# Modulation weight blocks of the attention stage: from slots of the weight ring to a buffer of their own

**Profile.** One profiled execution on the slowest core, in us unless ns is written; L12 is line 12 of the kernel. 1 busy time (PEld: TensorE's weight loads), 2 busy tenths in 40 slices (PEclk: granted clock), 3 DMA queues, 4 the chain that ended last, 5 costly groups with the idle time before them and its releaser, 6 DMA issues. The chain is left out here.

```text
span 2371.0 us, 26969 instructions
## 1 busy us (share of the span) xinstructions
PE 2281.1 (96%) x10635; PEld 1774.2 (75%) x10635; DVE 1038.6 (44%) x1949; ACT 491.9 (21%) x1139; POOL 690.3 (29%) x549
## 2 busy tenths in 40 slices
PE   6999988789999999999999999999999899999998
PEld 3454676567768888888888888886556678888887
DVE  4546975444325752135554423542623423112354
ACT  3101332223344000000210011112133431000002
POOL 0000000000010655564365555520010104555643
PEclk9999999889999999999999999999999999999999
DMA  9533334544332445223335432231122122232230
GB/s 331 174 134 104 111 107 146 171 151 106 93 99 71 143 142 178 61 74 98 107 115 170 143 95 70 77 107 35 36 75 72 36 71 71 72 107 60 74 98 36
DMA packets 255289, 250.18 MB, mean 106 GB/s; under 512 B 19874, under 2 KB 207420, under 8 KB 255036
## 3 DMA queue, kind: packets, MB, share of 16 engines
q1 hardware_dynamic: 254728, 248.30, 33.3%
q10 hardware_dynamic: 436, 0.15, 0.0%
HBM read 243.19 MB, written 4.19 MB: 104 GB/s over the span
## 5 line engine op out<-in xcount | busy, mean ns | idle before, releaser
L2000 POOL TENSOR_TENSOR w_sums<-ring 128x512 f32<-128x512 f32 x66 | 91.7, 1389 | 531.2 <-POOLq L1316 348.2
L2028 POOL TENSOR_TENSOR hidden<-rstd,h_act 128x256 f32<-128x256 f32 x66 | 53.8, 815 | 380.6 <-DVE h_act L2204 380.6
L2204 DVE TENSOR_TENSOR h_act<-ps,rstd 128x256 f32<-128x256 f32 x78 | 33.1, 424 | 238.5 <-PE ps L1902 141.9
L814 PE MATMUL ps<-h_act,ring 128*128 128x512 f32 (+1 forms) x288 | 128.4, 600 | 5.2 <-PEq L333 4.4
L1884 PE MATMUL ps<-h_sums,w_sums 128*128 128x256 f32 x528 | 127.4, 382 | 1.2 <-DVE h_sums L2140 0.7
L1896 PE MATMUL ps<-h_sums,w_sums 128*128 128x256 f32 x528 | 125.1, 380 | 2.5 <-DVE rstd L2176 2.5
L1902 PE MATMUL ps<-h_sums,ring 128*128 128x256 f32 x528 | 125.3, 380 | 1.4 <-DVE rstd L2183 1.4
L1850 PE MATMUL ps<-h_act,ring 128*128 128x256 f32 x528 | 125.4, 382 | 0.1
L1907 PE MATMUL ps<-h_act,w_sums 128*128 128x256 f32 x528 | 124.8, 379 | 0.0
L1890 PE MATMUL ps<-h_act,ring 128*128 128x256 f32 x528 | 124.8, 379 | 0.0
L1858 PE MATMUL ps<-h_act,ring 128*128 128x256 f32 x528 | 124.4, 380 | 0.0
(11 more groups left out here) (467 smaller groups left out, 4416.2 us busy)
## 6 DMA issues: line engine op xcount, KB each, us to landing
ring<-in_ffn_w_in SPq DMA_DIRECT2D x66, 1024.0 KB, 7.7
ring<-in_w_ada SPq DMA_DIRECT2D x12, 2048.0 KB, 10.0
ring<-in_w_mod SPq DMA_DIRECT2D x12, 2048.0 KB, 8.0
ring<-in_w_gate_up SPq DMA_DIRECT2D x22, 1024.0 KB, 8.3
ring<-in_ffn_w_out SPq DMA_DIRECT2D x32, 704.0 KB, 5.7
ring<-in_w_in SPq DMA_DIRECT2D x6, 2048.0 KB, 8.3
ring<-in_ffn_w_out SPq DMA_DIRECT2D x8, 1408.0 KB, 7.1
ring<-in_w_down SPq DMA_DIRECT2D x16, 704.0 KB, 5.9
```

What stands on the lines that cost most here:

```text
L814: last = pe.matmul(K.ps[i % 3][0:rows, :], lhs(w, item, j, k), hl(k), start=(k == 0), stop=(k == KT - 1))
L2000: pool.tensor_tensor(s1, a21, a22, ALU.add).then_inc(S["wsum"].sem, 1)
L2028: pool.tensor_tensor(one[:, j], F.gate1[f % 2], F.got21[f % 2], ALU.mult)
```

**Old kernel.**

| | before |
|---|---|
| device time, median of 3 runs | 2375.03 us (2374.34 to 2375.51) |
| span of the profiled execution, one more execution (first to last instruction) | 2371.0 us |
| TensorE busy | 2281.1 us (96%) |
| VectorE busy | 1038.6 us (44%) |
| DMA, mean over the span | 106 GB/s |
| mean granted TensorE clock | 0.981 |

**Computes.**

```python
mod = (c_act @ w_ada[l] + b_ada[l])[:, None, :]              # 1024 x 6144 weights, one row
sh_m, sc_m, ga_m, sh_f, sc_f, ga_f = jnp.split(mod, 6, axis=-1)
h = _rms_norm(x, g_pre_mix[l]) * (1.0 + sc_m) + sh_m
y = _hybrid_mixer(h, ...)                                    # attention of 512 tokens
x = x + ga_m * _rms_norm(y, g_post_mix[l])
...
xc = ada_out(xc, swiglu(ada_in(xc, modc, 0, norm_pre[l, 0]), ffn_w_in[l, 0], ffn_w_out[l, 0]),
             modc, 0, norm_post[l, 0], 0.5)                  # context, 256 tokens
```

**Change tried.** The modulation blocks `ada` 4 to 11 leave the ring's order. A new SBUF buffer `mod_half` (128 x 2 x 4 x 512, 2 MB) holds one of them in two halves of 1 MB. SyncE issues the halves between ring loads; the next block's half is issued once the sum before has read that half. The sums start in steps 3, 8, 13, ... 38, and the column products move to later places in the context stream. The semaphores of three earlier half loads are used again, with a base.

```diff
     for g in range(FT // 2):
-        if g >= CTX_SCORER // 2:
-            modulations("ada", 4 + g - CTX_SCORER // 2)
         items[("ctx_up", g)] = [
...
-    modulations("ada", 11)
     for d in range(KT):
         items[("ctx_down", d)] = [...
...
+        M.mod = K.sb("mod_half", [P, 2, 4, SEQ], st)
...
-    sum_slot = [-(-32 * j // SLOT) for j in range(8)]
+    late_in, half_done = [Tally(M.mod_in[half], 16 * 2 * MODS_FIRST // 3) for half in range(2)], []
+    sum_slot = [5 * j + 3 for j in range(8)]
...
+    def late_steps(dve, j):
+
+        m = K.mods_summed
+        K.mods_summed += 1
+        dve.wait_ge(K.mod_mm, m - 1)
+        acc = late_sums(m, 0)
+        for k in range(KT):
+            half, kk = k // 4, k % 4
+            c = K.cc1[:, k:k + 1]
+            if kk == 0:
+                late_in[half].wait(dve, 16 * (j + 1))
+            if k == 0:
+                ins = dve.tensor_scalar(acc, M.mod[:, half, kk, :], c, None, ALU.mult)
+            else:
+                dve.wait_ge(K.dve.sem, K.dve.n)
+                ins = dve.scalar_tensor_tensor(acc, M.mod[:, half, kk, :], c, acc, ALU.mult, ALU.add)
+            if k == KT - 1:
+                ins.then_inc(K.mod_sum, 1)
+                half_done.append((K.mod_sum, m + 1))
+            else:
+                K.dve.n += 1
+                ins.then_inc(K.dve.sem, 1)
+                if kk == 3:
+                    half_done.append((K.dve.sem, K.dve.n))
+            yield
...
-            columns = {CTX_SCORER + 2 * j + 2: (("ada", 4 + j), late_sums) for j in range(6)}
-            more = {1: (("ada", 10), late_sums), 3: (("ada", 11), late_sums)}
+            columns = {f: (("ada", 4 + j), late_sums) for j, f in enumerate((12, 15, 18, 20))}
+            more = {d: (("ada", 8 + j), late_sums) for j, d in enumerate((1, 3, 5, 7))}
...
-            steps = itertools.chain.from_iterable(modulation_steps(K, dve, ("ada", 4 + j), late_sums, 2)
-                                                  for j in range(8))
+            steps = itertools.chain.from_iterable(late_steps(dve, j) for j in range(8))
...
         @block.sync
         def _(sp):
+            ada = K.A["w_ada"][0].rearrange("(k p) n -> p k n", p=P)
+
+            def late(j):
+                for half in range(2):
+                    if j:
+                        sp.wait_ge(*half_done[2 * (j - 1) + half])
+                    sp.dma_start(M.mod[:, half], ada[:, 4 * half:4 * half + 4, 512 * (4 + j):512 * (5 + j)]).then_inc(
+                        late_in[half].sem, 16)
+
+            late(0)
+            K.ring.load_ahead(sp, ("ctx_up", 7))
+            late(1)
+            K.ring.load_ahead(sp, ("ctx_up", 8))
+            late(2)
+            K.ring.load_ahead(sp, ("ctx_up", 10))
+            late(3)
+            K.ring.load_ahead(sp, ("ctx_down", 0))
+            late(4)
+            K.ring.load_ahead(sp, ("ctx_down", 2))
+            late(5)
+            K.ring.load_ahead(sp, ("ctx_down", 4))
+            late(6)
+            K.ring.load_ahead(sp, ("ctx_down", 6))
+            late(7)
             K.ring.load_ahead(sp)
```

More of the change, by code:

```diff
@@ L718, in project_1 @@
         "stat_sq", "stat_mm", "stat_log", "stat", "scaled", "coefs"))
-    mod_in = [K.sem(f"p1_mod_in{i}") for i in range(3)]
+    mod_in = M.mod_in = [K.sem(f"mod_in{i}") for i in range(3)]
     mod_buf = [M.kd, M.vd, M.sel]
```

**Estimate beforehand.** The prediction took TensorE to bound the attention stage: 30.4 us of waits plus 16 us of half pace made 46 us saved; with a few us allowed for late fetches it forecast 2331 us, range 2322 to 2346.

**Outcome.** The edit saved 1.8% of the run time.

The changed kernel takes 2331.63 us (median of 4 runs, 2327.74 to 2333.84) against 2375.27 us before (2374.34 to 2376.19), 43.6 us less; the ratio is 0.9816, 95% interval 0.9804 to 0.9828.

A forecast was written before the change was run, and what follows sets the result against it.

The forecast's parts named there:

- All seven waits go: Attention stage: TensorE's seven waits for context FFN blocks, 30.4 us, should all go.
- some 40 us: Ring refills: issued two blocks ahead, two times 32 matmuls at about 0.24 us plus attention work, for a 7 to 10 us landing.
- 2.3 us a wait, 16 us: Attention stage: TensorE's half pace after each wait, neighbours included, costs about 2.3 us, 16 us for seven.
- 46 us: Attention stage: estimated saving, 30.4 us of waits plus 16 us of half pace.
- modulation blocks alternate with FFN blocks in the ring: Three-slot ring before the change: two FFN blocks never both far ahead; slots held by modulation sums are refilled late.
- three FFN blocks are resident: Ring after the change: without modulation blocks, three consecutive FFN blocks are resident, so all seven waits should go.
- a few us for late halves: New single buffer: each half's fetch has about three steps, 17 us or more; fits with little room, a few us allowed.
- The way to slower: Attention stage: colliding transfers, late blocks, half pace: 8 x (6 + 3) = 72 us against 46 saved, about 2401 us; slower 0.03.
- the predicted 2331 us: Whole kernel: predicted time, range 2322 to 2346 us; faster by over 0.2% given 0.94.

**Why the prediction was right in its sum, and where its cause was too narrow.**

**What the gain is.** In the attention stage of the kernel before, TensorE stood still seven times for a context FFN block, 30.4 us in all, and ran at half pace for a while after most of these waits. The slot into which the FFN block had to go was held by a modulation block. Each of the seven refills was issued the moment that VectorE's sum over that block ended (412.73 us end, 412.75 issue, in one case), only 1.1 to 7.0 us before TensorE needed the data, and the data came 7.4 to 9.4 us after the issue. After the change the stage has no such wait and takes 293.4 us instead of 340.5. That is 29.6 us of standing still and 17.5 us of slow matmuls.

**All seven waits go.** The prediction said that no wait for an FFN block would be left, since each refill would go out two blocks, some 40 us, ahead of its use. Right: no wait for a ring block is left in the stage, and the block whose refill went out at 368.04 us was first used at 406.46 us, 38.4 us later. One term of those 40 us was mis-sized: 64 product records of about 0.24 us stand in the trace for a block, so two blocks are 31 us of FFN products, where the prediction counted two times 32; the sum came out because the rest was taken too large.

**The slow matmuls behind the waits.** The prediction priced the half pace at 2.3 us a wait, 16 us; the two groups of matmuls that it showed give 1.5 and 1.8 us, and the rest was its estimate for their neighbours. Measured are 17.5 us, as the fall of TensorE's busy time over the same matmuls, with the granted clock of the stage going from 0.93 to 1.00. Of these, some 1.6 us lie at the stage's start, ahead of the first wait, so that some 16 us are left for the seven waits. In all, 46 us were forecast for the stage, and 47.1 measured. The page "TensorE: Matmul & The Clock Gate" of the Trainium skill, section "HAM oscillation", describes a kernel that waits for DMA, goes on at half clock, and pays for it beside the wait itself. This trace agrees: the granted clock was 0.59 from 421.1 to 428.0 us, behind the 7.29 us wait, and the slow matmuls cost some 16 us beside the 30.4 us of waits.

**Why the waits were there.** Here the prediction was too narrow. It said that modulation blocks alternate with FFN blocks in the ring, so that two FFN blocks are never far ahead and a slot that a sum holds is refilled late, and that the gain comes from taking the modulation blocks out so that three FFN blocks are resident. That is enough, but it isn't needed. With the modulation blocks left in the three slots, and only the sums, their column products and the ring's order moved to the new places, the kernel took 2331.1 us and the stage the same 293.4 us. The buffer with the sums at nearly the old pace took 2330.9 us. And the kernel before with seven sums one step earlier, nothing else, took 2340.5 us: there the blocks alternate as before, and four of the seven refills no longer cost a wait. The cause is the time between the end of a sum, which frees a slot, and the moment that TensorE needs what is loaded there: in the kernel before it was shorter than the 7.4 to 9.4 us that the data took. The alternation puts each of these FFN blocks behind a sum, and so makes the sum's end matter; it alone doesn't make a wait. The buffer takes the FFN blocks from behind the sums, the new order does so for most of them and leaves time for the rest, and each cures the whole loss. The new sum places in the old ring order were not tried, nor were sums so early that no wait would be left with the blocks alternating.

**The new buffer's price.** The prediction allowed a few us for late halves of the single buffer. None was late: they landed in 5.0 to 11.1 us, and VectorE waited for none, neither in the changed kernel nor with the sums at nearly the old pace. The way to slower (each of eight blocks 6 us late) did not begin.

**The total.** From 2375.3 the stage's 47.1 us would lead to 2328.2 us; measured were 2331.6. The missing 3 us are not in the stage. In the two profiles the changed kernel loses 6.5 us ahead of it: the stage began at 351.2 us after the change and at 344.7 before, behind a spell of slow matmuls of varying length (last section), which is also the main reason why TensorE's busy time fell by 9.9 us over the whole span and by 17.5 us in the stage. That the medians differ for the same reason is inferred from single profiles. So the predicted 2331 us hit as closely as it did partly by chance: an allowance that was not spent stood against a difference that was not foreseen.

**What to carry to other kernels.**

In a ring that several engines empty in turn, look at each wait for a block and ask which instruction freed its slot, and how long before the block's use. If that is less than a landing time, first try to reorder the ring together with its readers, which here gave as much as 2 MB of new buffer, or to let that reader go earlier, which gave four fifths of it. A change that does two things should be tried in its parts, since either may be the whole gain. When TensorE waits often, price the slow matmuls after the waits from its rows as well: here they added about half of the waits' own time.

**What the runs showed of the hardware beyond that.**

In all five profiles TensorE also falls to half pace for a while ahead of the attention stage, from about 284 us on, with no wait right ahead of it. In each, 32 small products of 31 columns, 2.49 us together, end about one us before it; whether they have to do with it, no run shows. The spell's length differs. In the stretch from 285 to 305 us TensorE is busy throughout, and the granted clock is 0.87 in the kernel before, 0.57 in the changed one and 0.74 in the run with the buffer at the old pace (columns: the stretch and its length, each engine's busy time and instructions with TensorE first, the granted clock, the DMA share, GB/s):

```profile
285.00:305.00 20.00, 19.90 (x55) 10.32 (x53) 18.49 (x39) 5.09 (x10) 0.00 (x0) 0.87 0.29 104
```
```profile
285.00:305.00 20.00, 20.00 (x33) 8.56 (x33) 18.49 (x39) 2.39 (x4) 0.00 (x0) 0.57 0.00 0
```
```profile
285.00:305.00 20.00, 20.00 (x44) 9.53 (x44) 18.49 (x40) 3.58 (x6) 0.00 (x0) 0.74 0.12 39
```

Four gate or up products took 2.08 us inside the spell and 1.13 us behind it, here in the changed kernel, where it ends at about 302 us:

```profile
298.71 2.08 PE L628 MATMUL ps<-h_act,ring 128*128 128x256 f32 x4
...
303.43 1.13 PE L628 MATMUL ps<-h_act,ring 128*128 128x256 f32 x4
```

The first transfer in which the changed kernel differs goes out at 304.6 us, behind the spell, so the new transfers did not lengthen it. It was longer in the three profiles with another ring order (the changed kernel, the buffer at the old pace, the ring at the new places) than in the two with the old order; five profiles don't tell whether that is chance, and it was not tried further.

A short wait can be followed by full pace at first. Behind the 1.91 us wait of the kernel before the first four products took 1.13 us, about the pace of an undisturbed stretch, and the next ten 3.96 us against 2.32:

```profile
445.85 1.13 PE L621 MATMUL ps<-h_act,ring 128*128 128x256 f32 x4 [1.91 <-DMA ring<-in_ffn_w_in]
...
447.30 3.96 PE L621 MATMUL ps<-h_act,ring 128*128 128x256 f32 x10
```

So the price of a wait is read over the next few matmul groups behind it, and not from the first alone.
